# Hybrid encoder block on eight cores: two x loads issued ahead of the stores, three squares moved, the first values and first keys of block 0 handled differently

## What was changed

SyncE issues the loads of tiles 12 and 13 between and behind the last two x transposes of block 0, ahead of the residual load and the four stores; before, they stood behind the stores. ScalarE in the steady loop does `square_o(j, 2)` and its rstd around `exps(j + 1, 3)` with `square_x(8)` and `square_x(9)` later; `normalise(8)` and `normalise(9)` move back on VectorE. A square waits for the matmul that read the previous square, no longer for the rstd. At the start the forget projections go in halves of 256 rows, the first values two heads at a time (64 matmuls of 256 columns for 128 of 128), tanh stands ahead of `square_x(4)`, scans stand ahead of `normalise(6)` and `(7)`, and VectorE copies the first keys. In the last block one square and one norm move.

```diff
@@ -272,7 +272,7 @@
             sp.dma_start(out=fgbc[:], in_=fg_d).then_inc(d_fgbc, 16)
             for j in range(NB):
                 if j + 2 < NB:
-                    for i in range(4):
+                    for i in range(0 if j == 0 else 2, 4):
                         load_x(4 * j + 8 + i)
                 load_xo(j, 2)
                 if j + 1 < NB:
...
@@ -283,6 +283,8 @@
                 if j + 2 < NB:
                     for i in range(4):
                         transpose_x(4 * j + 8 + i)
+                        if j == 0 and i >= 2:
+                            load_x(10 + i)
                 load_xo(j, 3)
                 for i in range(4):
                     store(j, i)
...
@@ -302,18 +304,18 @@
                                        xn_home(t)[:, d * 128:(d + 1) * 128], ident)
                 ins.then_inc(ring.full, 1)
 
-            def first_forget(hf):
+            def first_forget(h, hf):
 
                 if hf == 0:
-                    bank, prev = ps.put((GF, 0, 0))
-                    pe.wait_ge(d_wp[0], 16)
+                    bank, prev = ps.put((GF, 0, h))
+                    pe.wait_ge(d_wp[h], 16)
                 else:
-                    bank, _ = ps.get((GF, 0, 0))
+                    bank, _ = ps.get((GF, 0, h))
                 for t in (2 * hf, 2 * hf + 1):
                     pe.wait_ge(*hT_ready(t))
                 ts = slice(hf * 256, hf * 256 + 256)
                 for k in range(8):
-                    ins = pe.matmul(bank[:, ts], wp[:, 0, k, :], hT[0][:, k, ts], start=(k == 0), stop=(k == 7))
+                    ins = pe.matmul(bank[:, ts], wp[:, h, k, :], hT[0][:, k, ts], start=(k == 0), stop=(k == 7))
                 if hf:
                     ins.then_inc(ps.full, 1)
...
@@ -338,16 +340,20 @@
                                     start=(k == 0), stop=(k == 7))
                 ins.then_inc(ring.full, 1)
 
-            def first_values(h):
-
-                bank, prev = ps.put((GV, 0, h))
+            def first_values(n):
+
+                bank, prev = ps.put((GV, 0, n))
                 if prev:
                     pe.wait_ge(*read(prev))
+                h = n // 2 * 2
                 pe.wait_ge(d_wp[4 + h], 16)
-                for i in range(4):
+                pe.wait_ge(d_wp[5 + h], 16)
+                for i in range(2):
+                    t = n % 2 * 2 + i
                     for k in range(8):
-                        ins = pe.matmul(bank[:, i * 128:(i + 1) * 128], hT[0][:, k, i * 128:(i + 1) * 128],
-                                        wp[:, 4 + h, k, :], start=(k == 0), stop=(k == 7))
+                        ins = pe.matmul(bank[:, i * 256:(i + 1) * 256].rearrange("p (h c) -> p h c", h=2),
+                                        hT[0][:, k, t * 128:(t + 1) * 128],
+                                        wp[:, 4 + h:6 + h, k, :], start=(k == 0), stop=(k == 7))
                 ins.then_inc(ps.full, 1)
 
             def v_tile(j, i):
...
@@ -471,18 +477,22 @@
             pe.wait_ge(v_ini, 3)
             warm(16)
             pe.wait_ge(d_cb, 16)
-            for t in range(4):
+            for t in range(3):
                 transposes(t)
-                warm((8, 4, 2, 0)[t])
-            first_forget(0)
-            first_forget(1)
-            for h in range(1, 4):
-                inproj(0, GF, h)
+                warm((8, 4, 0)[t])
+            first_forget(0, 0)
+            transposes(3)
+            first_forget(1, 0)
+            first_forget(2, 0)
+            for h in range(3):
+                first_forget(h, 1)
+            inproj(0, GF, 3)
             transposes(4)
             first_values(0)
             transposes(5)
-            for h in range(1, 4):
-                first_values(h)
+            first_values(1)
+            first_values(2)
+            first_values(3)
             inproj(0, GQ, 0)
             transposes(6)
             inproj(0, GQ, 1)
...
@@ -666,11 +671,11 @@
                     act.wait_ge(v_kinv, 4 * (j - 1) + h + 1)
                 act.activation(out=tt[:, h, :], in_=bank[:], func=AF.Tanh, scale=0.5).then_inc(a_tanh, 1)
 
-            def first_v(h):
-                bank, full = ps.get((GV, 0, h))
+            def first_v(n):
+                bank, full = ps.get((GV, 0, n))
                 act.wait_ge(ps.full, full)
-                act.copy(out=vbf[0][:, :, h * 128:(h + 1) * 128],
-                         in_=bank[:].rearrange("p (i c) -> p i c", i=4)).then_inc(a_v, 1)
+                act.copy(out=vbf[0][:, n % 2 * 2:n % 2 * 2 + 2, n // 2 * 256:(n // 2 + 1) * 256],
+                         in_=bank[:].rearrange("p (i c) -> p i c", i=2)).then_inc(a_v, 1)
 
             def copy_v(j, i):
                 bank, full = ps.get((GV, j, i))
...
@@ -716,7 +721,7 @@
                 bank, full = ring.get(("o", j, i))
                 act.wait_ge(ring.full, full)
                 if 4 * j + i:
-                    act.wait_ge(a_ors, 4 * j + i)
+                    act.wait_ge(sx.full, sx.get(("so", (4 * j + i - 1) // 4, (i - 1) % 4))[1])
                 act.activation(out=osq[:], in_=bank[:], func=AF.Square).then_inc(a_osq, 1)
 
             def rstd_o(j, i):
...
@@ -740,7 +745,7 @@
             def square_y(j, c):
                 act.wait_ge(v_y, 4 * j + c + 1)
                 if 4 * j + c:
-                    act.wait_ge(a_crs, 4 * j + c)
+                    act.wait_ge(tr.full, tr.get(("sc2", (4 * j + c - 1) // 4, (c - 1) % 4))[1])
                 act.activation(out=csq[:], in_=yconv[c], func=AF.Square).then_inc(a_csq, 1)
 
             def rstd_c(j, c):
...
@@ -783,19 +788,20 @@
             act.wait_ge(v_pd, 1)
             act.activation(out=pd[:, 0:4], in_=pd[:, 0:4], func=AF.Exp).then_inc(a_exp, 1)
             act.activation(out=pd[:, 24:25], in_=epsb[:], func=AF.Tanh).then_inc(a_tab, 1)
+            tanh_f(0, 0)
+            tanh_f(0, 1)
             square_x(4)
-            tanh_f(0, 0)
+            tanh_f(0, 2)
             square_x(5)
-            for h in range(1, 4):
-                tanh_f(0, h)
+            tanh_f(0, 3)
             for h in range(4):
                 log_f(0, h)
+            first_v(0)
+            first_v(1)
+            exps(0, 0)
             square_x(6)
-            first_v(0)
-            exps(0, 0)
-            first_v(1)
+            first_v(2)
             square_x(7)
-            first_v(2)
             exps(0, 1)
             first_v(3)
             copy_hT(4)
...
@@ -809,12 +815,8 @@
                     if j and i == 1:
                         square_out(4 * j - 1)
                     tanh_f(j + 1, i)
-                    if j == 0 and i:
-                        first_k(i - 1)
                     if j == 1 and i in (1, 2):
                         square_x(4 * j + 7 + i)
-                if j == 0:
-                    first_k(3)
                 log_f(j + 1, 0)
                 log_f(j + 1, 1)
                 copy_v(j + 1, 0)
...
@@ -838,15 +840,15 @@
                 rstd_c(j, 0)
                 state(4 * j + 3)
                 square_y(j, 1)
+                square_o(j, 2)
                 exps(j + 1, 3)
+                rstd_o(j, 2)
                 if j == 0:
                     square_x(8)
-                square_o(j, 2)
+                copy_u(j, 2)
+                rstd_c(j, 1)
                 if j == 0:
                     square_x(9)
-                rstd_o(j, 2)
-                copy_u(j, 2)
-                rstd_c(j, 1)
                 square_o(j, 3)
                 state(4 * j + 4)
                 copy_u(j, 3)
...
@@ -884,9 +886,9 @@
             square_y(j, 2)
             square_o(j, 2)
             state(4 * j + 3)
+            square_o(j, 3)
             rstd_c(j, 2)
             rstd_o(j, 2)
-            square_o(j, 3)
             square_y(j, 3)
             rstd_o(j, 3)
             rstd_c(j, 3)
...
@@ -971,6 +973,11 @@
                 dve.wait_ge(a_ep, n + 1)
                 dve.scalar_tensor_tensor(out=qdec[j % 2][:, h, :], in0=bank[:], scalar=pd[:, 12 + h:13 + h],
                                          in1=bb[:, h, :], op0=ALU.mult, op1=ALU.mult).then_inc(v_q, 1)
+
+            def first_k(i):
+                bank, full = tr.get(("k", 0, i))
+                dve.wait_ge(tr.full, full)
+                dve.tensor_copy(out=ktok[:, i, :], in_=bank[:, 0:512]).then_inc(v_kt, 1)
 
             def mask_scores(j, i):
                 bank, full = sx.get(("sc", j, i))
...
@@ -1134,17 +1141,19 @@
             normalise(5)
             scan(0, 0)
             scan(0, 1)
+            scan(0, 2)
+            k_inverse(0, 0)
             normalise(6)
-            k_inverse(0, 0)
+            normalise(7)
             q_decayed(0, 0)
-            normalise(7)
-            scan(0, 2)
+            scan(0, 3)
             k_inverse(0, 1)
             q_decayed(0, 1)
-            scan(0, 3)
             for h in range(2, 4):
                 k_inverse(0, h)
                 q_decayed(0, h)
```

(18 more changed lines are left out.)

## The computation

```python
h = rmsnorm(x, norm_gain)                      # x: (8, 2048, 1024) float32
q, f_logit, v, z_a, u, gate_b, gate_c, z_b = split(h @ w_in)      # 8 groups of 512 columns
f = lb + (1 - lb) * sigmoid(f_logit);  log_f = log(f);  k = 1 - f
b = cumsum(log_f) in chunks of 64              # 4 heads of 128
scores = causal((q * exp(b)) @ (k * exp(-b)).T)
S_next = exp(g) * S + (k * exp(g - b)).T @ v   # g: b at the end of the chunk
o_a = grouped_rmsnorm(scores @ v + (q * exp(b)) @ S, 4 groups) * silu(z_a)
o_b = grouped_rmsnorm(gate_b * conv_w3(gate_c * u), 8 groups) * silu(z_b)
out = rmsnorm(x + concat(o_a, o_b) @ w_out, final_norm_gain)
```

## Baseline

| what | value |
|---|---|
| median of three runs (lowest to highest) | 353.49 us (353.38 to 354.84) |
| the profiled execution | 353.3 us, span of its slowest core 351.8 us |
| spans of the eight cores, granted TensorE clock | 347.9 to 351.8 us, 0.972 to 0.992 |
| busy over the span: TensorE, VectorE, ScalarE, GpSimd | 316.7 (90%), 236.4 (67%), 218.7 (62%), 41.0 us (12%) |
| TensorE busy in 0 to 14, 14 to 23, 23 to 46, 46 to 66 us | 7.24, 7.15, 19.89, 18.85 us |
| TensorE busy in 66 to 100, 100 to 126, 126 to 146 us | 30.58, 25.79, 12.69 us |
| TensorE busy in 146 to 212, 212 to 290, 290 to 352 us | 64.72, 76.72, 53.09 us |
| SyncE: store of tiles 2 and 3 begun; next x load (tile 12) issued | 128.56 us; 132.94 us |
| SyncE: last two transposes of x for block 2, then the load of the residual's x | 115.44 to 119.87 us; 119.96 us |

### One profiled run, no edit

One profiled execution on the slowest core, in us unless ns is written; L12 is line 12 of the kernel. 1 busy time (PEld: TensorE's weight loads), 2 busy tenths in 40 slices (PEclk: granted clock), 3 DMA queues, 4 the chain that ended last, 5 costly groups with the idle time before them and its releaser, 6 DMA issues.

```text
span 351.8 us, 6360 instructions; the slowest of 8 cores (347.9 to 351.8 us)
## 1 busy us (share of the span) xinstructions
PE 316.7 (90%) x1782; PEld 155.4 (44%) x1782; DVE 236.4 (67%) x403; ACT 218.7 (62%) x423; POOL 41.0 (12%) x97
## 2 busy tenths in 40 slices
PE   5588988997989996599899999999899999997992
PEld 2248544443434442254444444554444445542441
DVE  3636845796976650799877484889875477984565
ACT  3668878869574330985866334895666234768565
POOL 8351100001010210200010021000000011000004
PEclk9999999999999999699999999999999999998998
DMA  7999999998464856300040764000133231600114
GB/s 169 229 229 222 176 178 204 196 181 144 101 140 129 149 201 178 120 2 2 0 121 6 186 171 180 0 2 2 49 72 96 84 121 60 237 5 0 61 61 179
DMA packets 25233, 40.85 MB, mean 116 GB/s; under 512 B 16240, under 2 KB 16368, under 8 KB 24432
## 3 DMA queue, kind: packets, MB, share of 16 engines
q1 hardware_dynamic: 21168, 25.96, 25.2%
q0 software_dynamic: 3744, 14.22, 21.9%
q10 hardware_dynamic: 288, 0.28, 0.2%
HBM read 38.94 MB, written 8.39 MB: 135 GB/s over the span
## 4 chain that ended last, share of the span: by engine, by line
PE 65%; DVE 9%; issue 8%; DMA 7%; ACT 6%; POOL 2%; POOLq 1%; DVEq 0%; ACTq 0%; SPq 0%
PE ps L337 37%; PE ps L441 11%; PE ps L358 5%; DMA mixT<-x 5%; PE ps L458 3%; PE ps L349 2%; DMA xa<-x 2%; DVE xn L925 1%; PE sx L383 1%; ACT Rbf L711 1%; PE tr L433 1%; ACT em L697 1%; PE sx L426 1%; DVE Tst L995 1%; ACT sa L598 1%
## 5 line engine op out<-in xcount | busy, mean ns | idle before, releaser
L337 PE MATMUL ps<-hT,wg 128*128 128x512 bf16 x624 | 143.6, 381 | 0.5 <-ACT sa L768 0.2
L337 PEld LDWEIGHTS ps<-hT,wg 128*128 128x128 bf16 x624 | 60.1, 98 | 69.3 <-issue 4.0
L337 PE MATMUL ps<-hT,wp 128*128 128x512 bf16 x248 | 56.5, 379 | 1.2 <-ACT hT L654 1.2
L441 PE MATMUL ps<-wout,mixT 128*128 128x512 bf16 (+1 forms) x200 | 42.1, 370 | 0.0
L337 PEld LDWEIGHTS ps<-hT,wp 128*128 128x128 bf16 x248 | 23.8, 98 | 28.6 <-issue 1.7
L441 PEld LDWEIGHTS ps<-wout,mixT 128*128 128x128 bf16 x200 | 19.6, 98 | 22.1
L768 ACT ACTIVATE sa<-ps 128x512 f32<-128x512 f32 x30 | 17.5, 598 | 15.4 <-PE ps L337 11.9
L358 PE MATMUL ps<-wp,hT 128*128 128x512 bf16 x96 | 24.3, 399 | 0.0
L598 ACT ACTIVATE sa<-xa 128x1024 bf16<-128x1024 f32 x12 | 12.6, 1053 | 18.0 <-DMA xa<-x 16.0
L925 DVE SCALAR_TENSOR_TENSOR xn<-xa,rstd,gbc 128x1024 bf16<-128x1024 f32 x8 | 10.2, 1281 | 18.5 <-POOL rstd L1259 12.1
L711 ACT ACTIVATE Rbf<-Tst,dec 128x128 bf16<-128x128 f32 x60 | 19.2, 395 | 1.4 <-DVE Tst L995 1.4
(11 more groups left out here) (157 smaller groups left out, 504.2 us busy)
## 6 DMA issues: line engine op xcount, KB each, us to landing
wg<-w_g POOLq DMA_DIRECT2D x5, 1024.0 KB, 43.4
xa<-x SPq DMA_DIRECT2D x9, 512.0 KB, 5.4
bb<-x SPq DMA_DIRECT2D x8, 512.0 KB, 3.8
on<-x SPq DMA_DIRECT2D x8, 512.0 KB, 4.2
out<-on SPq DMA_DIRECT2D x8, 512.0 KB, 3.0
out<-bb SPq DMA_DIRECT2D x7, 512.0 KB, 2.6
wp<-w_p POOLq DMA_DIRECT2D x12, 256.0 KB, 19.3
wout<-w_out POOLq DMA_DIRECT2D x1, 2048.0 KB, 68.6
```

Source lines behind the costliest of these rows:

```text
L337: ins = pe.matmul(bank[:], w, hT[j % 2][:, k, :], start=(k == 0), stop=(k == 7))
L441: ins = pe.matmul(bank[:, 0:b - a], mixT[:, k, i * 128:(i + 1) * 128], wout[:, k, a:b], start=(n == 0), stop=(n == 7))
```

## A guess before measuring

TensorE, busy 90% of the span, was taken as the bound, so its idle time on the path counts. 8.9 + 2.5 + 1.8 + 0.2 = 13.4 us, less 0.9, gave 12.5 us: 341.0 us, range 338.0 to 345.0.

## Measured

New time over old: 0.9561, so faster.

The changed kernel takes 338.62 us, the median of four runs (337.49 to 339.66), against 354.16 us for the kernel before in its four runs: a ratio of 0.9561, 95% interval 0.9511 to 0.9611, 15.5 us less.

What follows compares the result with a forecast made beforehand.

Steps and rivals of the forecast that it cites:

- The main cause: Head of block 1: loads of tiles 12 and 13 issued at about 117 and 120 us; 8.9 us back.
- The clock behind the gap: Head of block 1: eight matmuls behind the gap take 3.50 us instead of 1.89, 1.6 us more for a dipped clock.
- the moved square: Block 0: third tile's square moves ahead of the exponentials; its sum held TensorE 2.54 us; part of the 2.5 us taken.
- the last block: Last block of the kernel: the change there gives 0.2 us.
- Block 0: Block 0: square ahead of the exponentials, two normalises out of the way of the query gates; 2.5 us together.
- The start: Start: waits of 1.20 us (copies into hT) and 1.15 us (keys) shrink by earlier scans and VectorE's copy; 1.8 us.
- a later tile 4: Start: tanh ahead of tile 4's square delays its transposes about 1 us, partly hidden; within the 0.9 us taken off.
- the residual load: Residual load now queues behind two x loads; with the delayed start, 0.9 us taken off.
- The strongest way to the other side: Early loads share DMA engines, so block 2's projections and the residual start late; the start loses the rest: 355.5 us.

## Afterwards

### Why the prediction was right, and where its sum was off

The prediction was 341.0 us, 12.5 us less than before; measured were 338.62 us, 15.5 us less.

**The main cause.** Of the 15.5 us, 8.4 come from one thing: SyncE no longer holds the loads of x tiles 12 and 13 back behind the four stores of block 0. With these two loads moved and nothing else, the kernel before took 345.7 us instead of 354.1. In the kernel before they were issued from 132.94 us; ScalarE waited 9.51 us for the first, VectorE had its normalise ahead of the first mask of block 1, and TensorE stood still for 7.31 us. In the changed kernel tile 12's load goes out at 114.14 us, and that wait is zero. The prediction took this step so and priced it at 8.9 us, from the slowest core; TensorE's wait was 4.4 to 7.3 us over the eight cores. Between block 0's output projection and the first sum of block 1 the median stretch shrank by 8.2 us (41.15 to 32.95).

**A late tile held more than VectorE.** With the first two masks put ahead of the normalises and the loads left late, the kernel took 353.4 us against 354.1. The wait of 7.3 us for the first mask became one of 4.39 us for a tanh, which stands behind ScalarE's own 9.45 us for the tile, and one of 2.20 us for the third mask, ahead of which the normalises still stood. So early data is enough to close the gap, and this order is not. Whether all four masks ahead would have won a part of it stays open. The Trainium skill, page "Trainium Architecture — The Big Picture", section "Inside one NeuronCore", says that every engine has an instruction stream of its own and that the streams meet only through semaphores. This trace agrees: one late tile stopped two streams (ScalarE for 9.51 us, and VectorE's normalise behind it), and TensorE needed something from both.

**The clock behind the gap.** The prediction added 1.6 us for eight matmuls that took 3.50 us instead of 1.89. From 140 to 150 us the mean granted clock on the slowest core was 0.66 of full speed before, and 1.00 after; these matmuls came behind 7.31 us in which TensorE stood still. Eight in 3.50 us is 0.44 us each, the 1.2 GHz level; eight in 1.89 us is 0.24 us each, the 2.4 GHz level. The stretch in the kernel before and in the changed kernel (busy us of TensorE, its weight loads, VectorE, ScalarE and GpSimd, then PEclk, DMA share, GB/s):

```profile
140.00:150.00 10.00, 5.39 (x23) 2.54 (x24) 6.83 (x9) 8.93 (x14) 2.16 (x4) 0.66 0.33 111
...
140.00:150.00 10.00, 10.00 (x66) 5.23 (x65) 9.07 (x21) 8.38 (x21) 0.18 (x1) 1.00 0.01 2
```

The Trainium skill, page "TensorE: Matmul & The Clock Gate", section "What's actually happening", says that an idle array falls to 1.2 GHz and a busy one runs at 2.4 GHz. The trace agrees: 0.66 behind the 7.31 us of standing still, 1.00 where there was no gap.

**The step that was mis-sized: the moved square, which was counted in block 0 alone.** The prediction took 2.5 us for the square of the third tile's outputs moved ahead of the exponentials, from the wait of 2.54 us in block 0. But that line stands in the steady loop, and the list of waits of the kernel before had four waits of TensorE for `osq`, 7.2 us together: 2.54, 1.17, 1.17 and 2.31 us. Blocks 1 and 2 gave 1.3 us each (9.33 to 8.00 us, and 7.60 to 6.28 us, in the stretches around the move). With the square put back in these two blocks alone the kernel took 341.4 us instead of 338.6, and the two stretches grew by 1.67 and 1.59 us. The 2.6 us of the move are most of what the measured gain (15.5 us) has over the forecast one (12.5 us). In the last block, priced at 0.2 us, the wait of 2.31 us for the square of the head outputs became one of 2.07 us for the convolution's square at the same place.

**Block 0 was right in size, in part by luck: two more terms nearly cancel.** The prediction took 2.5 us. With the old order put back in block 0 alone the kernel took 340.8 us, and the stretch from the second tile's sum to the last sum of the convolution went from 24.64 to 27.34 us, 2.7 us. The step as predicted is right: up to the third tile's sum the new order wins 2.7 us. Up to the fourth it wins 3.65 us (4.71 less the 1.06 of the start). This extra 1 us is a median over two kinds of cores of the kernel before: four had a granted clock of 0.79 from 84 to 92 us, behind the wait for the square, and lost 1.5 us by it; the other four kept 1.00 there, and stood 1.0 us a little later for the convolution's square. Then the normalise of tile 9, moved ahead of the convolution's last gate, holds TensorE for 1.08 us. With that normalise moved behind the gate the kernel took 337.5 us and the stretch 23.44 us, 1.2 us less. The prediction had neither the extra win nor the give-back.

**The start gave what was taken for it, where the clock was full.** The prediction took 1.8 us of two waits, 1.20 us (copies into hT) and 1.15 us (keys), and took off 0.9 us for a later tile 4 and for the residual load. In the changed kernel the first scores came 1.06 us earlier. But the granted clock was low somewhere from 18 to 33 us on four of its eight cores. Over all eight profiled executions, and only the cores whose mean granted clock from 18 to 33 us was 0.985 or more, the first scores came at 54.0 us with the old start (median of 24 cores), at 53.4 us with the old start but keys copied by VectorE (8 cores), and at 52.0 us with the new start (26 cores). So the start is worth 2.0 us, of which 0.6 us are the keys, and in the changed kernel's profile a low clock took about half of it back. The wait for keys shrank to 0.68 us instead of going, since the bank still has to be copied between two transposes. TensorE's wait for tile 4 grew (0.47 to 1.80 us on the slowest cores), but its transposes started only 0.2 us later in the median (26.2 to 26.4 us), not 1 us.

**The strongest way to the other side came true in small.** It said that early loads would share the DMA engines with the residual load and hold TensorE; its 355.5 us had no sum behind it. The residual load was late in every kernel with early loads. Where the profile shows VectorE waiting 1.1 to 2.9 us for it, the stretch from block 0's output projection to the first sum of block 1 took 32.64 us on every core, and beyond that it grew with the wait: 33.20 us at 3.54 us (the changed kernel's slowest core), 34.33 us at 4.51 us (the slowest core with the loads alone), 34.50 us at 4.69 us (the start of the kernel before put back). So the price on the slowest core was 0.6 us in the changed kernel and 1.7 us with the loads alone, where TensorE waited 0.44 us for VectorE's read of a bank and 0.93 us for its third mask.

### What to carry to other kernels

A queue that issues in program order turns a wait for a store's data into a wait for the load behind it: look at when a load is issued, not only at how long it takes, and put loads whose buffers are already free ahead of stores. Look too at what the moved load pushes back: here it was the residual's. Before reordering the engine that waits, see how many engines wait for the same late tile, and what else on the reordered engine stands behind it; here moving two masks of four won nothing clear. Check the releaser that a profile names against the waits in the program. When a line of a steady loop moves, count its wait in every block by the list of waits, and compare kernels stretch by stretch between fixed instructions, core by core, which tells 1.2 us apart where whole times scatter by 2.

### What the runs showed that was not expected

The clock of the start differs from core to core and run to run with the same program. In the changed kernel's profiled execution the mean granted clock from 14 to 18 us was 0.69 on core 3 and 0.60 on core 2, but 1.00 on cores 0, 1 and 5; on core 3 it was 0.56 from 18 to 23 us; from 28 to 33 us it was 0.67, 0.72 and 0.66 on cores 1, 2 and 4. On these last three TensorE had just waited 1.80 us or so for tile 4 and 0.56 to 1.43 us for weights, and sixteen matmuls of the first values took 3.3 to 3.5 us, as here on core 4:

```profile
28.39 3.39 PE L354 MATMUL ps<-wp,hT 128*128 128x256 bf16 x16 [1.43 <-DMA wp<-w_p]
```

On cores 0, 6 and 7, with such waits too (0.26 to 0.86 us for weights), they took 1.91 us at a clock of 1.00. Of the 32 cores profiled with the new start six had a clock below 0.985 from 18 to 33 us, and none of the 32 with the old one; whether the new start's longer waits make it likelier is not shown. The first scores came between 51.86 and 54.56 us over the eight cores, the four late ones being cores 1 to 4, and this difference of 2.7 us was still there at the end of the run's slowest and fastest cores (337.9 and 334.7 us). It is larger than the whole effect of the new start.
